# Pre-added squares, a second home for block 1's x, and casting DMAs in a fused mixer layer

### What is the reference?

```python
h = rms_norm(x, pre_g)                       # over 1024 channels
u, v, g_a, z, g_b = split(h @ w_in)          # 5 x 512 columns
a = gelu(u) * (w_s @ layer_norm(gelu(v)) + b_s) * silu(g_a)   # 128x128 mixing per head, chunks of 128 tokens
b = (real(fft2(z over sequence and group channels)) @ w_f + b_f) * silu(g_b)
y = concat(a, b) @ w_out
out = x + rms_norm(y, post_g)
```

### Which lines change?

The squares of a block are added on VectorE into one tile (sqv), and TensorE forms the sums as four columns with a ones vector as the moving operand; ScalarE adds eps; the diagonal extraction is gone. Block 1's xT lands in the space of wo and doesn't wait for block 0's h. w_out is loaded by DMAs that cast (GpSimd's queue). Staging has 12 slots instead of 8 (in the space of dft and postg, whose loads now wait for WZ), only pieces 2 and 3 are cast by ScalarE, and the order of steps in blocks 0 to 2 is another.

```diff
-N_STG = 8
-STG_SLOT = (0, 1, 2, 3, 4, 5, 6, 7, 0, 1, 2, 3, 4, 5, 6, 7, 0, 1, 6, 7)
-BY_SCALAR = (2, 3, 10, 11)
+N_STG = 12
+STG_SLOT = (0, 1, 2, 3, 4, 5, 6, 7, 8, 9, 10, 11, 0, 1, 2, 3, 8, 9, 10, 11)
+BY_SCALAR = (2, 3)
...
+    yield ("idf_ld", 0)
     yield ("xt", 0)
-    yield from some("ldw", 0, 1, 2, 3)
-    yield ("id_ld", 0)
-    yield from some("ldw", 4, 5, 6, 7)
-    yield ("xt", 1)
+    yield from some("ldw", 0, 1, 2, 3, 4, 5, 6, 7)
+    yield ("xt1", 0)
     yield from some("ldw", 8, 9, 10, 11, 12, 13, 14, 15)
...
     for i in range(4):
         yield ("sqa", i)
-        yield ("sqm", i)
-    yield from some("cw", 0, 1, 2, 3)
+    yield from some("cw", 0, 1)
+    yield from some("sqv", 1, 2, 3)
+    yield ("sqm", 0)
     yield ("r", 0)
     yield ("rb", 0)
+    yield from some("cw", 2, 3)
     yield from four("h", 0)
     yield from four("u", 0)
     yield from some("cw", 4, 5, 6, 7)
-    yield from some("sqa", 4, 5)
-    yield from some("v", 0, 1)
-    yield from some("sqm", 4, 5)
-    yield from some("sqa", 6, 7)
-    yield from some("v", 2, 3)
-    yield from some("sqm", 6, 7)
-    yield from some("cw", 8, 9, 10, 11)
+    yield from some("sqa", 4, 5, 6, 7)
+    yield from some("v", 0)
+    yield from some("sqv", 5, 6)
+    yield from some("v", 1)
+    yield from some("sqv", 7)
+    yield from some("v", 2)
+    yield ("sqm", 1)
     yield ("r", 1)
+    yield ("v", 3)
     yield ("rb", 1)
     yield from four("h", 1)
     yield from some("ln", *LN_LATER)
+    yield from some("cw", 8, 9, 10, 11)
     yield from four("gb", 0)
-    yield from four("u", 1)
     yield from some("cw", 12, 13, 14, 15)
     yield ("fold", 0)
+    yield from four("ga", 0)
     yield from four("v", 1)
-    yield ("fold", 1)
-
-    mixed = four("ga", 0) + four("gb", 1) + four("ga", 1)
-    after = {i + 1: [("WZ", i)] for i in range(8)}
-    for i, t in ((2, ("x", 8)), (3, ("x", 9)), (5, ("x", 10)), (6, ("x", 11)), (8, ("rb", 2))):
+
+    mixed = four("u", 1) + four("gb", 1) + four("ga", 1)
+    after = {i + 2: [("WZ", i)] for i in range(8)}
+    after[0] = [("fold", 1)]
+    for i, t in ((2, ("x", 8)), (3, ("x", 9)), (6, ("x", 10)), (7, ("x", 11)), (9, ("const", 0))):
         after[i] = after[i] + [t]
-    for i in range(4):
-        after.setdefault(8 + i, []).append(("h", 8 + i))
     yield from run(mixed, after)
-    yield from z(0) + z(1)
-    yield ("const", 0)
-    yield from four("gate", 0) + four("gate", 1)
+    yield from z(0)
+    yield ("rb", 2)
+    yield from four("h", 2)
+    yield from z(1)
+    yield from four("gate", 0)
...
+                if n == 2:
+                    gate1 = four("gate", 1)
+                    tasks = v[0:1] + gate1[0:1] + v[1:2] + gate1[1:2] + v[2:3] + gate1[2:3] + v[3:4] + gate1[3:4] + u + gb + z(n) + ga
...
+        stg += [dftf[:, 1024 * i:1024 * (i + 1)] for i in range(3)] + [postg[:]]
+        xt_b1 = [wo[:, 2 * i:2 * i + 2, :].bitcast(F32) for i in range(4)]
...
+                elif kind == "xt1":
+                    for i in range(4):
+                        h.dma_start(out=xt_b1[i], in_=xT_h[1, :, 2 * i:2 * i + 2, :]).then_inc(ld_xt1[i], 16)
...
-                    h.dma_start(out=dft[:], in_=dft_h[:, :]).then_inc(ld_dft, 16)
+                    h.dma_start(out=dft[:], in_=dft_h[:, :])._wait_ge(mm["WZ"], 8).then_inc(ld_dft, 16)
...
-                    for k in range(2):
-                        m = h.matmul(pm[:], lhsT=ones, rhs=sq_f[i][:, k, :], start=i == 0 and k == 0, stop=i == 3 and k == 1)
...
+                    for c in range(4):
+                        m = h.matmul(pm[:, c:c + 1], lhsT=sq_f[0][:, 0, 128 * c:128 * (c + 1)], rhs=ones[:, 0:1], start=True, stop=True)
...
+                elif kind == "r":
+                    h.wait_ge(c_set, 4)
+                    h.activation(out=stt[:, TX + 4 * o:TX + 4 * o + 4], in_=pM[bank["sq", o, 0]][:, 0:4], func=AF.Identity, bias=c_eps
+                                 )._wait_ge(mm["sq"], o + 1).then_inc(ms_done, 1)
...
-                elif kind == "wo":
-                    h.activation(out=wo[:, o, :], in_=wo_stg[o % 2], func=AF.Copy)._wait_ge(ld_wo[o % 2], 16 * (o // 2 + 1)).then_inc(wo_done, 1)
...
+                elif kind == "sqv":
+                    n, i = divmod(o, 4)
+                    if i > 1:
+                        h.wait_ge(sqv_done, 4 * n + i - 1)
+                    h.tensor_tensor(out=sq_f[0], in0=sq_f[0], in1=sq_f[i], op=ALU.add)._wait_ge(sq_done, o + 1).then_inc(sqv_done, 1)
+                    if i == 3:
+                        h.tensor_tensor(out=sq_f[0][:, 0], in0=sq_f[0][:, 0], in1=sq_f[0][:, 1], op=ALU.add)._wait_ge(sqv_done, o).then_inc(sqv_done, 1)
...
+                elif kind == "wo":
+                    h.dma_start(out=wo[:, o, :], in_=wout_h[o * 128:(o + 1) * 128, :])._wait_ge(h_done, 8).then_inc(ld_wo, 16)
```

More of the change, by code:

```diff
@@ L12 @@
 ALU = mybir.AluOpType
-AX = mybir.AxisListType.X
 N_CORES = 8
@@ L29 @@
 WIN_ORDER = ("u", "v", "gb", "ga")
-N_STG = 8
-N_PIECES = 20
-STG_SLOT = (0, 1, 2, 3, 4, 5, 6, 7, 0, 1, 2, 3, 4, 5, 6, 7, 0, 1, 6, 7)
-BY_SCALAR = (2, 3, 10, 11)
+N_STG = 12
+STG_SLOT = (0, 1, 2, 3, 4, 5, 6, 7, 8, 9, 10, 11, 0, 1, 2, 3, 8, 9, 10, 11)
+BY_SCALAR = (2, 3)
 LN_LATER = (2, 3)
@@ L64, in some @@
         return [(kind, o) for o in os]
+    yield ("idf_ld", 0)
     yield ("xt", 0)
-    yield from some("ldw", 0, 1, 2, 3)
-    yield ("id_ld", 0)
-    yield from some("ldw", 4, 5, 6, 7)
-    yield ("xt", 1)
+    yield from some("ldw", 0, 1, 2, 3, 4, 5, 6, 7)
+    yield ("xt1", 0)
     yield from some("ldw", 8, 9, 10, 11, 12, 13, 14, 15)
     yield ("tcs_ld", 0)
-    yield from some("ldw", 16, 17)
+    yield ("xt", 2)
+    yield from some("ldw", 16, 17, 18, 19)
+    yield from some("xl", 8, 9)
     yield ("const_ld", 0)
-    yield from some("ldw", 18, 19)
-    yield from some("xl", 8, 9)
-    yield ("xt", 2)
     yield from some("xl", 10, 11)
@@ L135, in steps @@
                 tasks = v + u + gb + z(n) + ga
-                at[10] = [("rb", m)]
+                if n == 2:
+                    gate1 = four("gate", 1)
+                    tasks = v[0:1] + gate1[0:1] + v[1:2] + gate1[1:2] + v[2:3] + gate1[2:3] + v[3:4] + gate1[3:4] + u + gb + z(n) + ga
+                late = 4 if n == 2 else 0
+                at[10 + late] = [("rb", m)]
                 for i in range(4):
-                    at[11 + i] = [("h", 4 * m + i)]
-                at[15] = loads
+                    at[11 + late + i] = [("h", 4 * m + i)]
+                at[15 + late] = loads
                 if n == 2:
+                    at[8] = [("fold", n)]
+                    at[4] = []
                     for k in range(8):
@@ L187, in bank_tables @@
         elif s[0] == "sqm":
-            groups += [("sq", s[1] // 4)] if s[1] % 4 == 0 else []
+            groups.append(("sq", s[1]))
         elif s[0] in GROUPS:
@@ L276, in build_program, with xt_of @@
         guf = gu[:].rearrange("p e (h c) -> p e h c", h=2).bitcast(F32)
+        dftf = f32(dft[:, 0:6144], "p c -> p c")
         stg = [t[:, 1024 * i:1024 * (i + 1)] for t in (zf, hef, hof, Tf) for i in range(2)]
-        wo_stg = [Tf[:, 0:1024], Tf[:, 1024:2048]]
+        stg += [dftf[:, 1024 * i:1024 * (i + 1)] for i in range(3)] + [postg[:]]
+        xt_b1 = [wo[:, 2 * i:2 * i + 2, :].bitcast(F32) for i in range(4)]
+        def xt_of(n, i):
+            return xt_b1[i] if n == 1 else xt[i][:]
         wsT_f = guf[:, 0:2, 1, :]
@@ L286, in build_program @@
         identf = E[0][:, 256:384]
-        diag = E[1][:, 0:512].rearrange("p (c t) -> p c t", c=4)
         sgf = sgb[:].rearrange("p e (h c) -> p e h c", h=2).bitcast(F32)
@@ L321, in build_program @@
         ld_xt = [sem(f"ld_xt{i}") for i in range(4)]
+        ld_xt1 = [sem(f"ld_xt1_{i}") for i in range(4)]
         ld_id, ld_idf = sem("ld_id"), sem("ld_idf")
@@ L324, in build_program @@
         ld_stg = [sem(f"ld_stg{i}") for i in range(N_STG)]
-        ld_wo = [sem(f"ld_wo{i}") for i in range(2)]
+        ld_wo = sem("ld_wo")
         ld_nyq = sem("ld_nyq")
@@ L328, in build_program @@
         st_last = sem("st_last")
-        c_set, wsb_done, cst_done, wb_done, wi_done, wia_done, wz_done, wo_done, tz_done = (
-            sem("c_set"), sem("wsb_done"), sem("cst_done"), sem("wb_done"), sem("wi_done"), sem("wia_done"), sem("wz_done"), sem("wo_done"), sem("tz_done"))
+        c_set, wsb_done, cst_done, wb_done, wi_done, wia_done, wz_done, tz_done = (
+            sem("c_set"), sem("wsb_done"), sem("cst_done"), sem("wb_done"), sem("wi_done"), sem("wia_done"), sem("wz_done"), sem("tz_done"))
         mm = {k: sem("mm_" + k) for k in GROUPS}
-        sqd_done, sqs_done, r_done = sem("sqd_done"), sem("sqs_done"), sem("r_done")
+        sqv_done, ms_done, r_done = sem("sqv_done"), sem("ms_done"), sem("r_done")
         sq_done, xe_done, xp_done, rh_done, rl_done, h_done, carry_done, fold_done = (
@@ L358, in freed @@
                 return [(sqy_done, 2 * o + half + 1), (yg_done, 2 * o + half + 1)]
```

(52 more changed lines are left out.)

### What does the profiler show before the change?

One profiled execution on the slowest core, in us unless ns is written; L12 is line 12 of the kernel. 1 busy time (PEld: TensorE's weight loads), 2 busy tenths in 40 slices (PEclk: granted clock), 3 DMA queues, 4 the chain that ended last, 5 costly groups with the idle time before them and its releaser, 6 DMA issues.

```text
span 887.7 us, 13277 instructions; the slowest of 8 cores (879.6 to 887.7 us)
## 1 busy us (share of the span) xinstructions
PE 828.0 (93%) x4336; PEld 418.6 (47%) x4336; DVE 575.9 (65%) x857; ACT 379.8 (43%) x761; POOL 263.9 (30%) x515
## 2 busy tenths in 40 slices
PE   4989898798999999998999999998999999998993
PEld 1445554354444464464444464464444554554441
DVE  1557475578876546569886546568886545648884
ACT  3344337632335645632336545532336456342331
POOL 0013203312443422402443332312444223202343
PEclk9899999999999999999999999999999999998997
DMA  8857557371783542472783641562684642004584
GB/s 241 280 174 227 185 167 217 111 261 52 259 280 116 173 143 78 160 229 80 245 278 120 189 143 58 180 187 99 212 301 151 191 115 77 1 2 141 170 278 169
DMA packets 44130, 149.51 MB, mean 168 GB/s; under 512 B 5440, under 2 KB 5728, under 8 KB 43936
## 3 DMA queue, kind: packets, MB, share of 16 engines
q1 hardware_dynamic: 34912, 115.37, 42.8%
q0 software_dynamic: 9152, 33.30, 9.3%
HBM read 115.06 MB, written 33.55 MB: 167 GB/s over the span
## 4 chain that ended last, share of the span: by engine, by line
PE 80%; DVE 6%; issue 6%; DMA 3%; POOL 2%; ACT 1%; SPq 1%; DVEq 0%; ACTq 0%; POOLq 0%
PE p_M L509 32%; PE p_M L670 25%; PE p_M L508 11%; PE p_M L589 5%; PE p_M L653 2%; DMA s_E<-identf 1%; PE p_M L606 1%; DMA s_T<-w_out 1%; DVE s_T L925 1%; DVE s_T L920 1%; PE p_M L541 1%; DVE s_T L919 1%; DVE s_E L897 1%; PE p_M L564 1%; PE p_M L574 1%
## 5 line engine op out<-in xcount | busy, mean ns | idle before, releaser
L509 PE MATMUL p_M<-s_H,s_wi 128*128 128x512 bf16 x1536 | 353.0, 385 | 1.4 <-DVE s_H L850 1.4
L509 PEld LDWEIGHTS p_M<-s_H,s_wi 128*128 128x128 bf16 x1536 | 150.4, 98 | 185.5 <-issue 9.7
L985 POOL TENSOR_TENSOR s_gu<-s_gu,s_sga 128x512 bf16<-128x512 bf16 x64 | 75.0, 1172 | 253.8 <-ACT s_sga L745 253.8
L778 ACT ACTIVATE s_gv<-p_M 128x512 f32<-128x512 f32 x128 | 75.2, 593 | 156.4 <-PE p_M L670 156.4
L670 PE MATMUL p_M<-s_wo,s_sgb 128*128 128x512 bf16 x512 | 121.0, 379 | 0.0
L670 PE MATMUL p_M<-s_wo,s_gu 128*128 128x512 bf16 x512 | 120.9, 379 | 0.0
L508 PE MATMUL p_M<-s_wi,s_H 128*128 128x512 bf16 x512 | 113.4, 379 | 4.5 <-ACT s_sga L745 3.4
L942 DVE TENSOR_TENSOR s_zt<-p_M,s_postg 128x512 f32<-128x512 f32 x128 | 82.4, 686 | 39.0 <-ACT s_gv L778 37.3
L850 DVE TENSOR_TENSOR s_H<-s_xt,p_M 128x1024 bf16<-128x1024 f32 x64 | 73.9, 1219 | 46.5 <-PE p_M L564 40.5
L880 DVE SCALAR_TENSOR_TENSOR p_M<-p_M,s_cols,s_cst 128x512 f32<-128x512 f32 x64 | 48.1, 751 | 73.1 <-PE p_M L606 73.0
L745 ACT ACTIVATE s_sga<-p_M 128x512 bf16<-128x512 f32 x64 | 38.2, 597 | 98.4 <-PE p_M L509 98.2
(11 more groups left out here) (99 smaller groups left out, 880.9 us busy)
## 6 DMA issues: line engine op xcount, KB each, us to landing
s_xt<-xT SPq DMA_DIRECT2D x64, 512.0 KB, 7.0
s_xs<-x SPq DMA_DIRECT2D x56, 512.0 KB, 7.6
s_he<-x SPq DMA_DIRECT2D x24, 512.0 KB, 5.5
s_ho<-x SPq DMA_DIRECT2D x24, 512.0 KB, 5.8
out<-s_he POOLq DMA_DIRECT2D x24, 512.0 KB, 3.9
out<-s_ho POOLq DMA_DIRECT2D x23, 512.0 KB, 5.7
s_vn<-x SPq DMA_DIRECT2D x16, 512.0 KB, 5.1
out<-s_vn POOLq DMA_DIRECT2D x16, 512.0 KB, 5.3
```

Of the source, the lines that this page charges most:

```text
L509: return h.matmul(pm[:].rearrange("p (a c) -> p a c", a=2), lhsT=wi[:, k, c0 + 128 * j:c0 + 128 * (j + 1)], rhs=halves(Hn[:, k, :]), start ...
L778: h.activation(out=gv[j % 2][:], in_=pM[bank[kind, o, dh]][:], func=AF.Square, scale=1.0 / 32.0, accum_out=col(SSY, 2, o, dh))._wait_ge(mm ...
L985: h.tensor_tensor(out=gus, in0=gus, in1=sga[o % 2][:], op=ALU.mult)._wait_ge(sga_done, o + 1).then_inc(gm_done, 1)
```

### How long did it take before?

| what | value |
|---|---|
| time, median of 3 (lowest to highest) | 890.5 us (889.99 to 890.79) |
| profiled execution: its own time | 889.21 us |
| profiled execution: span of the slowest core | 887.7 us |
| busy in the span: PE, DVE, ACT, POOL | 828.0, 575.9, 379.8, 263.9 us |
| PE busy in 0:10, 10:20, 20:30, 30:40, 40:50, 50:60 us | 0.42, 8.59, 5.82, 10.00, 8.82, 8.59 us |
| granted TensorE clock in the same stretches | 1.00, 1.00, 0.68, 0.98, 1.00, 0.83 |
| first matmul of a projection (u of block 0) | at 25.5 us |
| chain of waits, end of block 1's sums to gb's first matmuls | 48.8 to 53.5 us |
| PE waits up to 120 us for the factors spread in block 2 (L564) | 2.9 us |

### Faster or slower?

New time over old: 1.0174, so slower.

| | before | changed |
|---|---|---|
| median (lowest to highest) | 890.64 us (889.99 to 890.83, 4 runs) | 906.68 us (905.95 to 907.17, 3 runs) |
| ratio to before, 95% interval | | 1.0174 [1.0153, 1.0195] |
| span of the slowest core in the profile | 887.7 us | 905.1 us |
| busy PE, DVE, ACT, POOL | 828.0, 575.9, 379.8, 263.9 us | 822.5, 579.4, 370.8, 265.1 us |

The account below looks back on a forecast made before the run. TensorE was taken to bound the kernel, so its idle time and extra work up to block 3 were summed: 1 + 13 + 2 - 5 - 5 = +6 us, giving 896.5 us, range 887 to 904.

Parts of the forecast that it names:

- The first chain: Block 0 up to u: four VectorE additions of about 1.1 us each behind two weight casts put u about 1 us later.
- VectorE's serial stretch: Block 1: layer norms, additions, factors, h, later layer norms and a cast run ahead of gb, at 66 us, 13 us later.
- The clock after the idle time: At gb, after block 1's stretch: idle TensorE's clock will be low again, costing 2 us more.
- Blocks 1 and 2 give back 10 us: Shorter TensorE waits return about 5 us at block 2's broadcast and two short waits behind it, and 5 us in block 2.
- Block 2's broadcast: The wait for it and two short waits behind it were to be given back, about 5 us.
- the wait for block 3's factors: In block 2, TensorE's 3.5 us wait should mostly go, as ScalarE loses eight casts of w_out.
- The strongest way to the other side: VectorE's stretch overlaps better, gb only 7 us late, waits in blocks 1 and 2 return 11 us: 886 us; faster 0.18.

### Why the forecast had the direction and not the size

The main cause of the slowdown is the order of steps on VectorE in block 1. The first matmul of the gb projection waited 10.2 us for a weight cast that stood behind block 1's h and two layer norms, and 7.9 us went ahead of it in a wait for block 1's additions, which stood behind v's GELUs and between the layer norms. Moving the casts forward in the changed kernel took it from 906.68 to 897.75 us, moving squares and additions forward took it to 895.19 us, and both moves gave 888.1 us, ratio 0.999 [0.9954, 1.0025] to the kernel before. Pre-adding, column sums, the second home of x, twelve slots and casting DMAs were all in that last kernel: as a sum they neither cost nor gain time that these runs can show. That is a net: with both moves gb began 4.0 us ahead of the kernel before (49.24 and 53.28 us), and the first output projection at the same time (206.01 and 205.97 us).

Point by point, against the forecast of 896.5 us (887 to 904 us):

- *The first chain ends 1 us later.* It ended 3.1 us later. The additions took 1.2 us each (estimated at 1.1). Missing was a TensorE that starts from rest: it had done nothing before 21.8 us, so the column sums took 1.87 us, as long as block 1's did at a granted clock of 0.50 (0.95 us when they followed v's matmuls directly), and spreading the factors took 2.1 us instead of 1.3; the two make up 1.7 of the 2.1 us that were missing. The clock column shows 1.00 there all the same, so that the cause is read from these durations alone.
- *VectorE's serial stretch delays gb to 66 us, 13 us late.* The mechanism was right and the size nearly: 68.6 us, 15.3 us late. The additions ended at 52.9 us (forecast 51.3), sums, eps, power and broadcast then held VectorE idle for 5.55 us (forecast 4.6), and the wait for the cast was there. The forecast's sum counted the late start twice: 66 us was reached from a first GELU of v at 42.5 us, but counted from the kernel before (GELUs of u from 34.43 us, 2 us of them, 4 us of squares, 0.6 us of GELU) it is 41 us, so the 1 us is in it already. Without the second count the forecast would have been 895.5 us, further off; the error hid some of the miss.
- *The clock after the idle time costs 2 us.* The 64 matmuls from gb on took 17.02 us instead of 14.63 us: 2.4 us.
- *Blocks 1 and 2 give back 10 us.* **This step failed.** From the projection behind gb's 64 matmuls (17.7 us late) to the first output projection (16.6 us late) 1.1 us came back on the slowest cores, 2.0 us on the average of all eight. The waits of TensorE in that stretch shrank by only 4.2 us, from 16.4 to 12.2 us, and its matmuls took 3.2 us longer, most of it behind two waits of 4.0 and 2.95 us, where 8 matmuls took 3.3 us instead of 1.9 us at a granted clock of 0.56 and 0.61 (over all cores the rise is 0.9 us, as seven of the eight cores of the kernel before have the first of these places too). Block 2's broadcast still waited 2.0 us (2.9 before), and the wait for block 3's factors, which was to vanish with ScalarE's casts of w_out, went from 3.5 to 4.0 us. I took ScalarE's load for the cause of that wait without following the chain behind it.

  What those casts did hold up was v of block 3: a cast waited 8.88 us for its load, a SiLU stood behind it and TensorE waited 3.4 us; this wait went, as did one of 1.6 us for block 4's factors, and two waits came new, of 1.9 us for a gate of block 1 on VectorE and of 0.3 us for v's GELU.

  In the changed kernel v's second GELU came behind a square that waited 6.18 us for its x; block 1's gates (1.4 us each) stood between the layer norms on VectorE; and GpSimd issued four casting DMAs (2.33 us) right ahead of block 3's eps and power. With the issues moved away the factors came 4.5 us sooner and TensorE didn't wait, but 5.1 us of wait appeared a block later, behind squares that waited 8.8 us for their x, and the kernel took 907.16 us. With block 2's h moved forward it took 904.42 us, ratio 1.0148 [1.0113, 1.0183], an interval that overlaps the changed kernel's. So no single one of these holds the 10 us; which combination would free it is open.
- *The strongest way to the other side was that VectorE's stretch overlaps better.* It doesn't by itself: the two idle gaps of VectorE (8.83 and 5.55 us) are where the work would have fitted, and an engine that takes its list in order can't fill them.

At the first output projection the forecast had 6 us and the traces 16.6 us. The 10.6 us between them are the give-back (8.9 us: 10 forecast, 1.1 measured), 1.3 us in gb's start (15.3 us, where 1 and 13 were forecast) and 0.4 us of clock; the medians differ by 10.2 us. A sum of losses that is traced through the timeline and a sum of gains that is taken from a list of waits aren't of the same quality: a wait that ends is only a gain if nothing else on the same chain was nearly as late.

The page "PSUM — Partial Sum Buffer" of the Trainium skill, section "Engine vs sequencer instructions", says that the queues of ScalarE, VectorE and GpSimd are strictly first in, first out. The trace agrees: VectorE left the landed piece for gb alone during its 5.55 us gap (52.9 to 58.5 us), and with the casts placed ahead in its list they ran from 52.34 us on.

### What carries over to other kernels?

When work is moved to another engine, write down that engine's new list over the stretch and ask for each wait of the bottleneck engine which item in the list it needs and what stands ahead of it that it doesn't; here the place of four casts, four squares and their additions was worth 16 us, and the rest of the change nothing on balance. Fill the gaps in which an in-order engine waits for a round trip (sums, power, broadcast) with work that is ready, ahead of the step that waits. Count a wait as regained only after following its chain through every engine, DMA issues included, and compare the busy time of the bottleneck engine as well as its waits.

### What did the runs show of the hardware?

- A long idle stretch of TensorE cost more than its length: after idle time the granted clock was 0.50 (1.2 GHz), and the 64 matmuls from gb on took 2.4 us more. Short waits did it too, and not on every core: after a wait of 3.5 us in block 2 of the kernel before, 8 matmuls of 512 columns took 1.91 us on its slowest core and 2.80 to 3.62 us on the seven others.
- In the kernel before with late casts, core 0 had a granted clock of 0.81 from 140 to 260 us, with TensorE busy in 118 of the 120 us. From 220 to 260 us the 130 matmuls of the output projection took 434 to 438 ns each there, and 378 to 380 ns on core 2 at a granted clock of 1.00. Why six of eight cores had it was not found.
- GpSimd's eps addition on 128x4 elements took 0.20 us where VectorE wasn't folding and 1.10 us where its folds of bf16 tiles, with two operands in SBUF each, ran beside it (155.82 to 158.2 us). The page "SBUF — State Buffer" of the Trainium skill, section "SBUF: two separate sides", tells of a port pair that VectorE and GpSimd lock against each other for a whole instruction; the trace agrees with such a block, and no run isolates it.
- Eight DMAs that cast float32 to bf16 on the way landed 5.2 us (median) after their issue, and 12.5 us where they were issued within 8 us of each other beside loads of x; each issue held GpSimd for 0.54 to 0.76 us.
